# Three of four gate weight slots brought by casting transfers on GpSimd's queue

**Profiler page.** How to read it: one execution, slowest core, us unless ns; L and a number is a source line. 1 busy time by engine, 2 the same in 40 slices (tenths; PEclk the granted TensorE clock), 3 DMA queues, 4 the chain that set the end, 5 groups by cost and what they waited for, 6 DMA issues and landing times.

```text
span 525.0 us, 9168 instructions; the slowest of 8 cores (522.0 to 525.0 us)
## 1 busy us (share of the span) xinstructions
PE 509.3 (97%) x3319; PEld 288.2 (55%) x3319; DVE 299.2 (57%) x631; ACT 175.2 (33%) x254; POOL 90.9 (17%) x121
## 2 busy tenths in 40 slices
PE   7999999999999999999999999998999999999994
PEld 3688545666767767655544455544454444444441
DVE  1545462224585698867588788775575333434533
ACT  2678642111111111144243754554541011111111
POOL 1013121017044180031122200020100000001000
PEclk9999999999999999999999999998999999999999
DMA  7996958908345281450012569987221634434532
GB/s 223 331 344 199 211 114 132 174 7 134 55 82 82 32 138 26 82 82 12 1 51 39 87 107 177 120 125 117 41 45 37 213 145 143 141 131 161 188 138 81
DMA packets 49679, 62.32 MB, mean 119 GB/s; under 512 B 35995, under 2 KB 36363, under 8 KB 49091
## 3 DMA queue, kind: packets, MB, share of 16 engines
q1 hardware_dynamic: 43715, 45.19, 31.5%
q0 software_dynamic: 5632, 16.25, 20.5%
q10 hardware_dynamic: 288, 0.29, 0.2%
HBM read 60.16 MB, written 11.13 MB: 136 GB/s over the span
## 4 chain that ended last, share of the span: by engine, by line
PE 86%; DVE 5%; issue 3%; ACT 3%; DMA 1%; POOL 1%; DVEq 0%; POOLq 0%; SPq 0%; ACTq 0%
PE pp L364 29%; PE pp L409 21%; PE pp L519 20%; PE pp L448 8%; PE pp L422 4%; DMA s_xf<-x 1%; DVE s_smv L909 1%; PE pp L348 1%; PE pp L473 1%; ACT s_sl L702 1%; DVE s_sml L922 1%; ACT s_xT L609 1%; POOL s_sml L1210 1%; ACT s_junk L599 0%; PE pp L402 0%
## 5 line engine op out<-in xcount | busy, mean ns | idle before, releaser
L364 PE MATMUL pp<-s_xT,s_ring 128*128 128x512 bf16 (+2 forms) x1088 | 176.5, 319 | 4.6 <-DVE s_ug L961 1.9
L364 PEld LDWEIGHTS pp<-s_xT,s_ring 128*128 128x128 bf16 x1088 | 93.0, 98 | 83.3 <-issue 8.0
L409 PE MATMUL pp<-s_ring,s_xT 128*128 128x512 bf16 x384 | 85.0, 379 | 0.0
L409 PEld LDWEIGHTS pp<-s_ring,s_xT 128*128 128x128 bf16 x384 | 54.6, 145 | 25.7
L519 PE MATMUL pp<-s_WO,s_mixA 128*128 128x512 bf16 x256 | 60.5, 379 | 0.0
L519 PE MATMUL pp<-s_WO,s_mixB 128*128 128x512 bf16 x256 | 60.5, 379 | 0.0
L635 ACT ACTIVATE s_th<-pp 128x512 f32<-128x512 f32 x32 | 19.2, 598 | 110.6 <-PE pp L409 110.6
L865 DVE SCALAR_TENSOR_TENSOR s_X<-s_th,pp 128x256 bf16<-128x256 f32 x64 | 24.0, 415 | 51.6 <-ACT s_th L635 51.4
L725 ACT ACTIVATE s_yjunk<-s_yb 128x1024 bf16<-128x1024 f32 (+1 forms) x16 | 16.9, 1056 | 89.7 <-DVE s_yb L1044 89.7
L519 PEld LDWEIGHTS pp<-s_WO,s_mixB 128*128 128x128 bf16 x256 | 25.1, 98 | 30.2
L519 PEld LDWEIGHTS pp<-s_WO,s_mixA 128*128 128x128 bf16 x256 | 24.9, 98 | 30.0 <-issue 0.2
(11 more groups left out here) (124 smaller groups left out, 504.4 us busy)
## 6 DMA issues: line engine op xcount, KB each, us to landing
s_xf<-x SPq DMA_DIRECT2D x16, 512.0 KB, 15.1
s_ring<-w_in POOLq DMA_DIRECT2D x16, 512.0 KB, 8.0
s_yb<-x SPq DMA_DIRECT2D x16, 512.0 KB, 4.0
y<-s_yb SPq DMA_DIRECT2D x15, 512.0 KB, 2.9
s_wst<-w_in SPq DMA_DIRECT2D x4, 1024.0 KB, 15.9
s_WO<-w_out POOLq DMA_DIRECT2D x8, 512.0 KB, 8.5
s_vW<-w_in POOLq DMA_DIRECT2D x4, 512.0 KB, 10.7
s_st<-st SPq DMA_DIRECT2D x4, 480.0 KB, 10.6
```

What stands on the lines that cost most here:

```text
L364: ins = pe.matmul(out=bk[:, j * 512:j * 512 + n], lhsT=ring[:, s, k, j * 128:(j + 1) * 128], rhs=xT[:, k, col:col + n], start=(k == 0), st ...
L409: ins = pe.matmul(out=bk[:, j * 512:(j + 1) * 512], lhsT=xT[:, k, 2 * u + j:SEQ:PH], rhs=w, start=(k == 0), stop=(k == 7))
```

**Old kernel.**

| | before |
|---|---|
| time, median of 3 runs | 527.0 us (525.58 to 527.14) |
| profiled execution: its own time | 526.59 us |
| span of the profiled core (slowest of 8; 522.0 to 525.0 us) | 525.0 us |
| TensorE matmul busy | 509.3 us, 97% |
| VectorE busy | 299.2 us, 57% |
| ScalarE busy | 175.2 us, 33% |
| GpSimd busy | 90.9 us, 17% |
| SyncE's queue (q1) | 45.19 MB, 31.5% of 16 engines' span |
| GpSimd's queue (q0) | 16.25 MB, 20.5% of 16 engines' span |
| a casting slot in `ring`, issue to landing | 8.0 us (median of 16) |
| a slot in `wst`, issue to landing | 15.9 us (median of 4) |

**Reference program.**

```python
h = _rmsnorm(x, norm_g)
z = h @ w_in
a_val, a_gl, a_gate, b_u, b_v, b_gate = jnp.split(z, [...], axis=-1)
a_in = a_val * jax.nn.sigmoid(a_gl)
a_conv = _depthwise_conv_valid(jnp.concatenate([conv_buf, a_in], axis=1), conv_w, conv_b)
a_out = jax.nn.silu(_layernorm(a_conv, a_ln_g, a_ln_b)) * jax.nn.silu(a_gate)
...
b_out = b_u * gated * jax.nn.silu(b_gate)
y = x + jnp.concatenate([a_out, b_out], axis=-1) @ w_out
```

**Modification.** Slot 0 stays as it is, with a `wst` of one slot. Slots 1 to 3 are no longer on SyncE's queue and no longer cast by VectorE. GpSimd issues each of them as a casting transfer straight into `ring`, slot 1 after the power of x tile 0, slot 2 after that of tile 1, slot 3 after that of tile 2. TensorE waits for the transfer's semaphore instead of VectorE's cast. The waits for all four casts become waits for one.

```diff
-        wst = at("wst", r3, [128, 4, 2048], F32)
+        wst = at("wst", r3, [128, 2048], F32)
...
-        d_wst = [sem("d_wst%d" % i) for i in range(4)]
+        d_wst = sem("d_wst")
+        d_gw = [sem("d_gw%d" % i) for i in range(3)]
...
             def gate(s, p):
                 i = G_ORDER.index((s, p))
                 bk = pairs.take(pe, ("g", s, p), act_sg, i + 1)
-                if p == 0:
-                    pe.wait_ge(dve_wc, s + 1)
+                if p == 0 and s == 0:
+                    pe.wait_ge(dve_wc, 1)
+                if p == 0 and s:
+                    pe.wait_ge(d_gw[s - 1], 16)
...
-            def weight_cast(s):
-                dve.wait_ge(d_wst[s], 16)
-                dve.tensor_copy(out=ring[:, s, :, :].rearrange("p k j -> p (k j)"),
-                                in_=wst[:, s, :]).then_inc(dve_wc, 1)
+            def weight_cast():
+                dve.wait_ge(d_wst, 16)
+                dve.tensor_copy(out=ring[:, 0, :, :].rearrange("p k j -> p (k j)"), in_=wst[:]).then_inc(dve_wc, 1)
...
-                    dve.wait_ge(dve_wc, 4)
+                    dve.wait_ge(dve_wc, 1)
...
-            weight_cast(0)
+            weight_cast()
             x_out(0)
             for t in (2, 3):
                 x_scale(t)
                 x_apply(t)
-            weight_cast(1)
             x_out(1)
-            weight_cast(2)
             for t in (4, 5):
                 x_scale(t)
                 x_apply(t)
-            weight_cast(3)
             x_out(2)
...
+            def load_gate(s):
+                pool.dma_start(out=ring[:, s, :, :].rearrange("p k j -> p (k j)"),
+                               in_=win_d[s]).then_inc(d_gw[s - 1], 16)
+
...
                 pool.wait_ge(dve_ms, t + 1)
                 power(xr[0:P, t:t + 1], xms[0:P, t:t + 1], P, 1, pool_x)
+                if t < 3:
+                    load_gate(t + 1)
...
-            def load_gate(s):
-                sp.dma_start(out=wst[:, s, :], in_=win_d[s]).then_inc(d_wst[s], 16)
+            def load_gate():
+                sp.dma_start(out=wst[:], in_=win_d[0]).then_inc(d_wst, 16)
...
             load_x(0)
             load_x(1)
-            load_gate(0)
+            load_gate()
             load_x(2)
             load_x(3)
-            load_gate(1)
-            load_gate(2)
             load_x(4)
             load_x(5)
-            load_gate(3)
             load_x(6)
             load_x(7)
...
-            sp.wait_ge(dve_wc, 4)
+            sp.wait_ge(dve_wc, 1)
```

**Forecast.** Data arrival at the start was taken as the bound: slot 1's gate 2.7 us late, later loads in time, sum about 3 us slower; predicted 530.0 us, 8 times in 10 between 526.3 and 533.5.

**Effect.** Run time stayed within half a per cent, up by 0.27%.

| | before | changed |
|---|---|---|
| time, median | 526.96 us (525.58 to 527.19) | 528.27 us (527.8 to 528.7) |
| ratio | | 1.0027, 95% interval 1.0018 to 1.0037 |
| profiled execution: spans of the 8 cores | 522.0 to 525.0 us | 524.4 to 526.6 us |
| the same, mean of the 8 | 523.6 us | 525.6 us |
| VectorE busy, profiled core | 299.2 us | 296.0 us |

The kernel became slower by 1.3 us from median to median, 1.4 us (0.9 to 2.0) by the ratio: the direction of the forecast, and less than half of its 3 us.

A forecast was written before the change was run, and what follows sets the result against it.

The forecast's parts named there:

- a part that the forecast put at nothing: Behind slot 1's gate at the start: slots 2 and 3 arrive in time and later x tiles keep their places, no loss.
- A late start is carried to the end nearly whole: From about 20 us TensorE hardly pauses, so a delay of the first gate matmuls reaches the end nearly whole.
- VectorE's cast of slot 1 had been worth up to 0.5 us: Cast at 19.08 us: without it slot 1's first gate would start up to 0.5 us sooner than 20.45 us.
- The second queue's data would run from 11.3 us: Slots 1 and 2, issued near 9.1 and 11.4 us, compete from 11.3 us with slot 0 and x tiles 2, 3.
- The queues would share evenly: From 11.3 us: slot 0 about 1 us later, x tile 2 about 2, x tile 3 about 3.5, slot 1's gate 2.7.
- One core's times for all eight: Start of the kernel: single profiled times, such as slot issues near 9.1 and 11.4 us, served for the whole forecast.
- Slots 2 and 3 would arrive in time: After slot 1's gate: slots 2 and 3 arrive in time, with no loss counted for them.
- A longer pause might cost TensorE its clock: TensorE's pause before slot 1's gate: if longer, it could cost the full clock and add to the loss; no size given.

**Why the prediction had the direction and not the size.**

The main cause of the slower time is the arrival of data at the start. Slots 1 and 2, moved to a second queue, are brought beside the x tiles instead of behind them. On the mean of the 8 cores x tile 3 lands at 16.90 us instead of 14.96, and the slots come no sooner for it: slot 1 lands at 19.28 us instead of 18.20, slot 2 at 24.69 instead of 21.81. From slot 0's first gate matmul to the fillers behind slot 2's first gates TensorE needs 15.96 us on the mean of the 8 cores instead of 14.34, and the time rises by 1.4 us (ratio 1.0027). With slots 1 to 3 not loaded at all the same stretch takes 14.18 us and the time is back (ratio 1.0003). The forecast had this mechanism; its sum put the whole loss, 2.7 us, ahead of slot 1's gate. Measured, that gate starts 0.9 us later on the mean, and 0.7 us more is lost behind it, in a part that the forecast put at nothing.

- **A late start is carried to the end nearly whole: right.** 1.6 us more in that stretch gave 1.4 us in the time, and 2.6 us more, with the slots issued one power later, gave 3.0 us. What follows the stretch took a core 494 to 495 us, or 495 to 496.5 where its clock dipped near 360 us, before the change and after it alike.
- **VectorE's cast of slot 1 had been worth up to 0.5 us: right, and gone.** TensorE waited 0.37 to 0.59 us for that cast on seven of the eight cores before, and for no cast of slots 1 to 3 afterwards.
- **The second queue's data would run from 11.3 us: wrong, the first mis-sized term and the step that failed.** The forecast took slot 1's issue at 9.1 us and about 2 us to its first packet, for which it named no row. On the core that it was read from, the issue starts at 8.41 us and the first packet comes at 13.0 to 13.5. By then slot 0 was in and x tile 2 nearly: on the mean of the 8 cores slot 0 landed at 11.72 us instead of 11.70, where the forecast had 1 us, and tile 2 at 13.71 instead of 13.64, where it had 2 us. Of tile 3 only a part was left, and it came 1.9 us later instead of 3.5. The profile of before held a hint: there a casting slot took 8.0 us from issue to landing, and 3.1 us for its 1 MB leaves about 5 us (an estimate that takes no account of waiting in its queue).
- **The queues would share evenly: wrong, in the other direction.** They take turns packet by packet (146 and 151 packets in 5 us), and as a slot's packet carries 8 KB of source against 4 KB for x, the slots have 59% of the time and x 42%. With packets of half the size the counts were equal again (181 and 186) and x had 49%. The Trainium skill says in "DMA: Bandwidth & Descriptors", section "Queues, rings and completion order", that each DMA engine goes round its queues packet by packet; these equal counts of packets, as the profile counts them, agree.
- **One core's times for all eight: the second mis-sized term.** A core whose x tile 0 comes early takes its power early, issues slot 1 early and so hits tile 3 harder. On the four cores where tile 0 was squared at 4.5 to 5.2 us, tile 3 was squared 3.3 to 4.8 us after tile 2; on the four with 6.3 to 8.1 us it was 1.5 to 2.5 us. In the kernel before, the cores with a late tile 0 were late at the fillers behind slot 2's first gates (29.2 us on the mean, against 28.1 for the early ones), so the early ones had time to give. On the late cores these fillers moved by 1.1 us, on the early ones by 2.1. The metric is the slowest core, and 1.4 us lies near the smaller number. This is read from one execution of each kernel. The split returns in the run with four more fillers (4.5 to 5.2 us on the early cores, 1.9 to 4.2 on the late ones) and is gone where slots 1 to 3 are not loaded (1.3 to 1.6 and 1.2 to 1.9 us).
- **Slots 2 and 3 would arrive in time: right for slot 3, wrong for slot 2, which added to the loss.** Slot 2's gate waited 0.46 to 0.80 us on three of the eight cores, and nothing waited for slot 3. With slot 1 put back on SyncE's queue and slot 2 issued one power later than in the change, slot 2's gate waited 1.6 to 2.5 us on all cores, and the ratio was 1.0058.
- **A longer pause might cost TensorE its clock: it did, on one core.** Core 1 was busy for 2.07 of 5 us, then ran 2.5 us at a granted clock of 0.50 (1.2 GHz), and from the first of its 80 gate matmuls to the filler behind them it took 10.40 us instead of 8.73. That made it the slowest core (526.6 us), but the next had 526.2, and the seven cores that kept 1.00 at the start took 525.5 us on the mean instead of 523.6 for the same seven before. So the clock isn't the main cause. With four fillers more in the pause the ratio was 1.0034, and the slowest core had kept its clock at the start.
- **The casting transfer as such is not the reason.** With the slots brought as f32 on the same queue and VectorE's casts kept, the ratio was 1.0038 and x had 41% of the engines' time. The source bytes per time are the same with and without the second queue (1.60 and 1.64 MB in 5 us).

Holding slot 1 back doesn't help either: with all three slots issued one power later, tile 3 was on time, slot 1's gate waited 0.9 to 2.7 us for slot 1, and the ratio was 1.0056. The one queue of before brings things in the order in which TensorE asks for them, and near enough in time that taking the slots away gains nothing.

What stays open: no run shows what the 4 to 5 us between a slot's issue and its first packet are spent on. How late x tile 3 comes varies (3.0 us after tile 2 in one execution, 3.9 us in another with the same loads), and so the split of the loss between tile 3 and the slots is that of single profiled executions. No kernel was tried that issues the slots ahead of the first power.

**What to carry to other kernels.**

Where the DMA engines are full, as here, moving a load to another queue adds no rate; it gives the load turns, by packets, beside what was to come first, and here the moved slots themselves landed 1.1 and 2.9 us later. A single queue in the order of use can be the better schedule, and removing an engine's work that only stands in the chain for 0.5 us doesn't pay for breaking it. Read issue to first packet and issue to landing from transfers of that queue under the same load, and do it on the early and the late cores before the sum is made.

**What the runs showed of the hardware.**

- On GpSimd's queue the first packet of slot 1 came 4.2 to 5.4 us after the start of its issue on the 8 cores of the changed kernel (read in steps of 0.5 us), and a slot's landing 10.7 to 16.0 us after it, against a median of 8.0 us for the later slots in the profile of before.
- A full transfer's issue took GpSimd 1.02 us; two halves took 1.56 us.
- Pause and clock did not go together simply: in the changed kernel the granted clock fell to 0.50 (1.2 GHz) after a pause of 2.93 us on core 1 and stayed at 1.00 (2.4 GHz) after 2.62 us on core 5; in the run with more fillers it fell after 2.13 us on one core, and after 3.31 us on another it stayed at 1.00.
- From 345 to 375 us some cores have a mean clock of 0.94, four of eight before, five of eight after the change and four of eight without the slots; it costs about 1.7 us there (8.75 on core 4 instead of 7.07 us on core 1 for the same 32 matmuls, after the change) and is part of why cores with the same start end apart.
